# Gates of a top-k expert layer spread by a one-pass fp32r matmul of 256 columns for each token, its two halves added when they leave PSUM

### Which function is being tuned?

```python
sc = jnp.einsum('thpd,hpnd->thpn', q, subkeys)
v1, i1 = lax.top_k(sc[:, :, 0], 16); v2, i2 = lax.top_k(sc[:, :, 1], 16)
cand = (v1[..., :, None] + v2[..., None, :]).reshape(T, 8, 256)
best, pos = lax.top_k(cand, 16)
e1 = jnp.take_along_axis(i1, pos // 16, axis=-1)
e2 = jnp.take_along_axis(i2, pos % 16, axis=-1)
experts = (e1 * 128 + e2).reshape(T, 128)
gates = jax.nn.softmax(best, axis=-1).reshape(T, 128)
...
act = jax.nn.gelu(jnp.einsum('tkd,td->tk', u_tab[experts], x))
y = jnp.einsum('tk,tkd->td', gates * act, v_tab[experts])
```

### What does the change do?

The gate is split, after its softmax, into a part rounded to fp32r and the remainder, held as two columns of `sel4`; `eT` holds both, transposed. For each token VectorE writes `hotA` twice, with the high and with the low part, side by side, all one-hots as fp32r. TensorE makes one fp32r matmul of 256 columns a token, so that four tokens fill two PSUM banks; there are two such pairs where there were four single banks. ScalarE copies the high half to `gst` as before; VectorE then adds the low half to it in place (`add_low`), one spread later, and that addition frees the pair of banks.

```diff
@@ -181,9 +181,9 @@
         iF = at("iF", R1 + 26 * KB, [P, SLOTS])
         jF = at("jF", R1 + 26 * KB + 512, [P, SLOTS])
         dec = at("dec", R2 + 12 * KB, [P, SLOTS, TOPK])
-        sel3 = at("sel3", R2 + 20 * KB, [P, 3, SLOTS])
+        sel4 = at("sel4", R2 + 20 * KB, [P, 4, SLOTS])
         gsm = at("gsm", R2 + 22 * KB, [P, 4, PEER_HEADS])
-        eT = at("eT", R2 + 4 * KB, [P, 3, T])
+        eT = at("eT", R2 + 4 * KB, [P, 4, T])
 
         arow = at("arow", R2 + 24 * KB, [P, 512])
         cact = at("cact", R2 + 26 * KB, [P, DC, 32])
@@ -192,8 +192,8 @@
         assert R2 + 28 * KB <= NT
 
         gst = at("gst", R1, [P, 2, P, TB])
-        hotA = at("hotA", R2 + 12 * KB, [P, 2, 4, P])
-        hotB = at("hotB", R2 + 20 * KB, [P, 2, 4, P])
+        hotA = at("hotA", R2 + 12 * KB, [P, 2, 4, 2, P], F32R)
+        hotB = at("hotB", R2 + 20 * KB, [P, 2, 4, P], F32R)
 
         gbuf = at("gbuf", R1, [P, 2, BATCHES, BUNCH * TB])
         abuf = at("abuf", R1 + 16 * KB, [P, 2, BUNCH, T])
@@ -270,6 +270,7 @@
         eT_ready = sem("eT_ready")
         spread_mm = sem("spread_mm")
         spread_free = sem("spread_free")
+        spread_hi = sem("spread_hi")
         hot_ready = sem("hot_ready")
         sq_ready = sem("sq_ready")
         sq_added = sem("sq_added")
@@ -382,6 +383,10 @@
         def spreads(p):
             return range(-(-4 * p // 3), -(-4 * (p + 1) // 3))
 
+        def part(r, a):
+            b = 2 + 2 * (r % 2)
+            return ps[:, b:b + 2, :].rearrange("p b (t a i) -> p (b t) a i", t=2, a=2)[:, :, a, :]
+
         block = ctx.enter_context(nc.Block())
 
 
@@ -645,8 +650,8 @@
             def selected(t):
 
                 pe.wait_ge(sel_ready, t + 1)
-                for a in range(3):
-                    last = nc.tensor.transpose(ps[:, 2 + t, a * P:(a + 1) * P], sel3[:, a, :], ident)
+                for a in range(4):
+                    last = nc.tensor.transpose(ps[:, 2 + t, a * P:(a + 1) * P], sel4[:, a, :], ident)
                 last.then_inc(selT, 1)
 
             def spread(r, i):
@@ -654,8 +659,9 @@
                 pe.wait_ge(spread_free, i * SPREAD + (r + 1))
                 pe.wait_ge(hot_ready, i * SPREAD + (r + 1))
                 for j in range(4):
-                    out_t = ps[:, 2 + r % 4, j * P:(j + 1) * P]
-                    last = mm(out_t, hotB[:, r % 2, j, :], hotA[:, r % 2, j, :], start=True, stop=True)
+                    cols = slice((j % 2) * 2 * P, (j % 2 + 1) * 2 * P)
+                    last = mm(ps[:, 2 + 2 * (r % 2) + j // 2, cols], hotB[:, r % 2, j, :],
+                              hotA[:, r % 2, j].rearrange("p a i -> p (a i)"), start=True, stop=True)
                 last.then_inc(spread_mm, 1)
 
             pe.wait_ge(cact_ready, 1)
@@ -704,7 +710,7 @@
                     elif m == DC - 1:
                         last.then_inc(unit_used, 1)
 
-            pe.wait_ge(spread_free, 4 + SPREAD_LOOPS * SPREAD)
+            pe.wait_ge(spread_free, 2 + SPREAD_LOOPS * SPREAD)
             pe.wait_ge(mod_ready, SPREAD_LOOPS + 3)
             for v in range(RING):
                 value_unit(v, first=v == 0)
@@ -1081,10 +1087,10 @@
                 for t in range(TT):
                     if u == SELECTED_AT[t] - 2:
                         act.wait_ge(gx_ready, t + 1)
-                        activation(sel3[:, 2, :], sel3[:, 2, :], ACT.Exp).then_inc(gx_done, 1)
+                        activation(sel4[:, 2, :], sel4[:, 2, :], ACT.Exp).then_inc(gx_done, 1)
                     if u == SELECTED_AT[t]:
                         act.wait_ge(selT, t + 1)
-                        activation(eT[:, :, t * P:(t + 1) * P], ps[:, 2 + t, 0:3 * P].rearrange("p (a q) -> p a q", a=3),
+                        activation(eT[:, :, t * P:(t + 1) * P], ps[:, 2 + t, :].rearrange("p (a q) -> p a q", a=4),
                                    ACT.Copy).then_inc(eT_ready, 1)
 
 
@@ -1095,16 +1101,16 @@
                 if q == 0:
                     act.wait_ge(g_stored[half], i * 32 + 16 * (batch // 2 + 1))
                 act.wait_ge(spread_mm, i * SPREAD + (r + 3))
-                activation(gst[:, half, :, 4 * q:4 * q + 4].rearrange("p i t -> p t i"),
-                           ps[:, 2 + r % 4, :].rearrange("p (t i) -> p t i", t=4), ACT.Copy).then_inc(spread_free, 1)
+                activation(gst[:, half, :, 4 * q:4 * q + 4].rearrange("p i t -> p t i"), part(r, 0), ACT.Copy)\
+                    .then_inc(spread_hi, 1)
                 if q == TB // 4 - 1:
-                    act.wait_ge(spread_free, i * SPREAD + (r + 5))
+                    act.wait_ge(spread_free, i * SPREAD + (r + 3))
                     act.dma_start(gate_dram[bass.ds(i * 4 + batch, 1)].rearrange("b j n -> (b j) n"),
                                   gst[:, half].rearrange("p i t -> p (i t)")).then_inc(g_stored[half], 16)
 
             act.wait_ge(tk_done, 2 * PEER_HEADS)
             act.wait_ge(sel_ready, TT)
-            act.sem_inc(spread_free, 4)
+            act.sem_inc(spread_free, 2)
             for s in g_stored:
                 act.sem_inc(s, 16)
             with act.Fori(0, SPREAD_LOOPS) as i:
@@ -1470,7 +1476,7 @@
                     last = V.max_index(pos[:, TOPK * h + 8:TOPK * h + 16], best[:, h, 8:16], cand2[:, h])
                 if t:
                     dve.wait_ge(selT, t)
-                link(V.tensor_tensor(sel3[:, 2, :].rearrange("p (h k) -> p h k", k=TOPK), best[:, :, :],
+                link(V.tensor_tensor(sel4[:, 2, :].rearrange("p (h k) -> p h k", k=TOPK), best[:, :, :],
                                      best[:, :, 0:1].broadcast_to([P, PEER_HEADS, TOPK]), ALU.subtract))
                 V.sem_inc(gx_ready, 1)
                 V.tensor_scalar(posi[:, :], pos[:, :], 4, None, ALU.logical_shift_right)
@@ -1482,13 +1488,14 @@
                                          where[:, :].unsqueeze(2).broadcast_to([P, SLOTS, TOPK]), ALU.is_equal))
                     d4 = dec[:, :, :].rearrange("p (h k) a -> p h k a", k=TOPK)
                     link(V.tensor_tensor(d4, d4, place[v].unsqueeze(2).broadcast_to(full), ALU.mult))
-                    link(V.reduce_sum(sel3[:, v, :], dec[:, :, :], AX_X))
+                    link(V.reduce_sum(sel4[:, v, :], dec[:, :, :], AX_X))
                 dve.wait_ge(gx_done, t + 1)
-                gate = sel3[:, 2, :].rearrange("p (h k) -> p h k", k=TOPK)
+                gate = sel4[:, 2, :].rearrange("p (h k) -> p h k", k=TOPK)
                 link(V.reduce_sum(gsm[:, 0, :], gate, AX_X))
                 link(V.reciprocal(gsm[:, 1, :], gsm[:, 0, :]))
-                V.tensor_tensor(gate, gate, gsm[:, 1, :].unsqueeze(2).broadcast_to([P, PEER_HEADS, TOPK]),
-                                ALU.mult).then_inc(sel_ready, 1)
+                link(V.tensor_tensor(gate, gate, gsm[:, 1, :].unsqueeze(2).broadcast_to([P, PEER_HEADS, TOPK]), ALU.mult))
+                link(V.tensor_copy(sel4[:, 3, :].bitcast(F32R), sel4[:, 2, :]))
+                V.tensor_tensor(sel4[:, 2, :], sel4[:, 2, :], sel4[:, 3, :], ALU.subtract).then_inc(sel_ready, 1)
 
             def add_bias(dst, s, n, bias):
 
@@ -1500,6 +1507,13 @@
 
             V.sem_inc(mod_ready, 1)
             dve.wait_ge(eT_ready, TT)
+            def add_low(r, i):
+
+                dve.wait_ge(spread_hi, i * SPREAD + (r + 1))
+                where = gst[:, r // (TB // 4) % 2, :, 4 * (r % (TB // 4)):4 * (r % (TB // 4)) + 4]
+                where = where.rearrange("p i t -> p t i")
+                V.tensor_tensor(where, part(r, 1), where, ALU.add).then_inc(spread_free, 1)
+
             with dve.Fori(0, SPREAD_LOOPS) as i:
                 for r in range(SPREAD):
                     dve.wait_ge(spread_mm, i * SPREAD + (r + 1))
@@ -1508,9 +1522,15 @@
                                     four.unsqueeze(2).broadcast_to([P, 4, P]), ALU.is_equal)
                     for j in range(4):
                         tok = bass.ds(i * (4 * SPREAD) + (4 * r + j), 1)
-                        last = V.tensor_scalar(hotA[:, r % 2, j, :], iota, eT[:, 0, tok], eT[:, 2, tok],
+                        V.tensor_scalar(hotA[:, r % 2, j, 0, :], iota, eT[:, 0, tok], eT[:, 3, tok],
+                                        ALU.is_equal, ALU.mult)
+                        last = V.tensor_scalar(hotA[:, r % 2, j, 1, :], iota, eT[:, 0, tok], eT[:, 2, tok],
                                                ALU.is_equal, ALU.mult)
                     last.then_inc(hot_ready, 1)
+                    if r:
+                        add_low(r - 1, i)
+                    if r == SPREAD - 1:
+                        add_low(r, i)
                     if r == 16:
                         dve.wait_ge(ada_turned, i + ADA_EARLY)
                         add_bias(modraw[:, bass.ds(i + ADA_EARLY - 1, 1), :], ADA_EARLY - 1, 1,
```

### What did one profiled run look like?

How to read it: one execution, slowest core, us unless ns; L and a number is a source line. 1 busy time by engine, 2 the same in 40 slices (tenths; PEclk the granted TensorE clock), 3 DMA queues, 4 the chain that set the end, 5 groups by cost and what they waited for, 6 DMA issues and landing times.

```text
span 3452.9 us, 41466 instructions
## 1 busy us (share of the span) xinstructions
PE 3254.0 (94%) x14966; PEld 2584.8 (75%) x14966; DVE 1905.2 (55%) x2797; ACT 1099.3 (32%) x1524; POOL 1196.8 (35%) x490
## 2 busy tenths in 40 slices
PE   6689999999999989999999899898889998989999
PEld 4568668888888878888888678544568886868887
DVE  5548894666666525555555671778643336553333
ACT  3332233444444422222222332345322213222221
POOL 3123243333333344444444222100134443434442
PEclk9889999999999999999999999888899999999999
DMA  5022775555555565555555311100222222222222
GB/s 147 32 74 90 276 274 183 187 186 183 191 182 198 183 204 195 192 191 194 194 194 194 125 65 56 43 0 1 67 76 93 99 97 80 98 73 98 98 97 74
DMA packets 191913, 456.22 MB, mean 132 GB/s; under 512 B 11544, under 2 KB 79256, under 8 KB 189208
## 3 DMA queue, kind: packets, MB, share of 16 engines
q1 hardware_dynamic: 86688, 310.57, 26.3%
q10 hardware_dynamic: 105080, 143.66, 12.1%
HBM read 381.31 MB, written 72.88 MB: 132 GB/s over the span
## 4 chain that ended last, share of the span: by engine, by line
PE 83%; DVE 12%; ACT 2%; issue 1%; DMA 0%; ACTq 0%; SPq 0%; DVEq 0%
PE ps L494 25%; PE ps L495 25%; PE ps L496 25%; PE ps L658 3%; DVE nrm L1348 1%; PE ps L832 1%; PE ps L626 1%; DVE std L1327 1%; DVE stats L1601 1%; PE ps L814 1%; DVE Ed L1627 1%; DVE rstd L1334 1%; DVE dec L1484 1%; DVE hn_lo L1342 1%; PE ps L823 0%
## 5 line engine op out<-in xcount | busy, mean ns | idle before, releaser
L466 POOL TENSOR_TENSOR unit_lo<-unit_raw,unit_hi 128x1024 fp32r<-128x1024 f32 x486 | 1196.6, 2469 | 2229.6 <-ACT unit_hi L934 2228.5
L494 PE MATMUL ps<-hn_hi,unit_hi 128*128 128x512 f32 x2248 | 910.2, 405 | 52.4 <-DVE hn_lo L1342 31.7
L495 PE MATMUL ps<-hn_lo,unit_hi 128*128 128x512 f32 x2248 | 883.9, 393 | 0.0
L496 PE MATMUL ps<-hn_hi,unit_lo 128*128 128x512 f32 x2248 | 883.6, 393 | 0.0
L934 ACT ACTIVATE unit_hi<-unit_raw 128x1024 fp32r<-128x1024 f32 x486 | 504.6, 1055 | 661.2 <-DMA unit_raw<-w_units 498.1
L494 PEld LDWEIGHTS ps<-hn_hi,unit_hi 128*128 128x128 f32 x2248 | 426.9, 190 | 198.2 <-issue 69.9
L496 PEld LDWEIGHTS ps<-hn_hi,unit_lo 128*128 128x128 f32 x2248 | 426.8, 190 | 90.8
L495 PEld LDWEIGHTS ps<-hn_lo,unit_hi 128*128 128x128 f32 x2248 | 428.1, 190 | 85.4 <-issue 3.8
L494 PE MATMUL ps<-gp_hi,unit_hi 128*128 128x512 f32 x1024 | 399.3, 390 | 8.4 <-DVE gp_lo L1540 8.4
L495 PE MATMUL ps<-gp_lo,unit_hi 128*128 128x512 f32 x1024 | 399.2, 390 | 0.0
L496 PE MATMUL ps<-gp_hi,unit_lo 128*128 128x512 f32 x1024 | 399.1, 390 | 0.0
(11 more groups left out here) (236 smaller groups left out, 3816.6 us busy)
## 6 DMA issues: line engine op xcount, KB each, us to landing
unit_raw<-w_units SPq DMA_DIRECT2D x486, 512.0 KB, 3.3
araw<-ada_units SPq DMA_DIRECT2D x96, 512.0 KB, 6.0
act_dram<-stage ACTq DMA_DIRECT2D x32, 1024.0 KB, 6.1
gate_dram<-gst ACTq DMA_DIRECT2D x16, 2048.0 KB, 8.1
gbuf<-gate_dram ACTq DMA_DIRECT2D x32, 1024.0 KB, 6.3
abuf<-act_dram ACTq DMA_DIRECT2D x32, 1024.0 KB, 9.9
x<-x_t SPq DMA_DIRECT2D x8, 256.0 KB, 6.0
x_dram<-x ACTq DMA_DIRECT2D x1, 2048.0 KB, 8.3
```

Of the source, the lines that this page charges most:

```text
L466: nc.gpsimd.tensor_tensor(lo[:, u % RING], raw[:, u % RING], hi[:, u % RING].bitcast(F32), ALU.subtract).then_inc(lo_ready, 1)
L494: mm(dst, wh, ah, start=start, stop=False)
L495: mm(dst, wh, al, start=False, stop=False)
L496: return mm(dst, wl, ah, start=False, stop=stop)
```

### How fast was the old version?

| | |
|---|---|
| time, median of 3 runs | 3458.77 us (3450.98 to 3459.42) |
| profiled execution: time, span | 3454.71 us, 3452.9 us |
| mean granted TensorE clock | 0.965 of full speed |
| TensorE busy | 3254.0 us (94%) |
| VectorE busy | 1905.2 us (55%) |
| ScalarE busy | 1099.3 us (32%) |
| GpSimd busy | 1196.8 us (35%) |
| chain that ended last | PE 83%, DVE 12%, ACT 2%, issue 1% |

### Faster or slower?

Run time went up by 2.3%.

The changed kernel takes 3535.42 us (median, 3534.89 to 3536.2); the ratio to the kernel before is 1.0231, 95% interval 1.0219 to 1.0243. The kernel before has a median of 3456.45 us over four executions, so the change costs about 79 us; 3498 had been forecast.

A forecast was written before the change was run, and what follows sets the result against it. VectorE was to bound the spreads: 15.6 us of work plus 5.5 to 6.5 of subtractions, taken as 22 us for four spreads. The stage grows about 40 us to 704, plus 2 outside: 3498 us, between 3435 and 3555.

The forecast's parts named there:

- TensorE gains about 52 us: TensorE's spreads: four matmuls of 0.12 us replace eight fp32 passes, saving about 0.4 us a spread, 52 over 128 spreads.
- VectorE's terms: VectorE's work per spread: eight hotA about 2.1 us, hotB 0.6, interleaved addition 1.2; 15.6 us for four spreads.
- GpSimd's subtraction stops the one-hots: VectorE beside GpSimd: each unit's subtraction adds up to 2.15 us of standing still, three adding 5.5 to 6.5.
- VectorE as a steady limit, 22 us for four spreads: Stage of the spreads: VectorE's 21 to 22 us exceed TensorE's 19.1; at 22 the stage takes 704 us, about 40 more.
- Half a microsecond for fewer buffers and the wait for the copy: Spreads: fewer PSUM buffers and the addition waiting for ScalarE's copy cost perhaps another 0.5 us.
- 2 us outside the stage: Outside the stage of the spreads: a few short operations of the split add some 2 us.
- The strongest way to the other side: Spreads: subtraction hidden in VectorE's waits or beside a 0.7-us addition; TensorE remains limit, about 3415 us; faster overall 0.17.

### Why was the prediction right in direction and half in size?

The main cause: VectorE has 2.1 us more to do for each spread (four more one-hots, 1.0 us, and the addition of the low half, 1.1 us from its start to the next operation's), and GpSimd's subtraction of 2.4 us, made once for each unit of weights, still stops it when it meets a one-hot (44 times in the 96 units, some 90 us). TensorE, which never waited for VectorE in this stage, now waits 88 us for the one-hots and loses 40 us more behind those waits, about 33 of them at half clock. The matmul gives 55.5 us. Together that is 72.6 us of the stage, and some 8 come ahead of it.

- **TensorE gains about 52 us: right.** Four fp32r matmuls of 256 columns take 0.47 us of TensorE's time (1031.92 to 1032.39), a unit with one spread 5.94 us where it took 6.35. With the addition left out, the stage took 605.9 us at full clock and without a wait, 55.5 less than before, and the kernel 3407.71 us, 1.4% faster than before.

- **VectorE's terms: right.** The forecast had eight one-hots at 2.1 us, 0.6 for the other matrix, 1.2 for the addition. The one-hots start 0.26 us apart, the addition takes 1.21. An addition in the interleaved layout needs nearly twice the 0.69 us of VectorE's contiguous products of the same size, as ScalarE's copy does (1.12 us, and 0.60 for the gelu's contiguous 512).

- **GpSimd's subtraction stops the one-hots: right for one stop, too many of them.** A one-hot takes 0.34 us alone and 2.45 beside a subtraction of 2.41. With that cut to 32 of 1024 columns the one-hots took 0.36 us on the mean, TensorE's waits fell from 88.1 to 28.5 us and the time to 3449.57 us. The Trainium skill (SBUF — State Buffer, "SBUF: two separate sides") says that VectorE in its two-port modes and GpSimd share a pair of ports as an exclusive lock, held for a whole instruction; the trace agrees in the length of the stop, and no run here shows the mode of the one-hots. But the forecast let every subtraction stop VectorE, 5.5 to 6.5 us for four spreads. In the changed kernel 44 of 96 did, about 90 us in all or 2.8 us for four spreads.

- **VectorE as a steady limit, 22 us for four spreads: the step that failed, near the right size by luck.** VectorE was busy only 583 of 737 us, 18.2 us for four spreads. The stage took 22.9 (734.0 / 32), and is made up otherwise: 18.9 of TensorE's own work, 2.8 of waits, 1.25 behind the waits. VectorE works unevenly: when it is ahead it waits for ScalarE's copy (142 us in all), and the subtraction passes in that wait and beside the addition behind it, which it doesn't stop (1.14 to 1.26 us). At a pair of spreads VectorE falls behind, then meets a subtraction at every unit, needs about 5.9 us a spread (`hotB` at 858.10, 863.96, 869.89 and 875.71) against TensorE's 5.94 and cannot catch up, until the next pair makes TensorE wait 4 to 5 us. Twelve such waits cost 56.6 us. With the addition put one spread later VectorE hardly waited for the copy, was stopped by 90 of the 96 subtractions, was busy 671 of 703 us, and the kernel took 3502.68 us: there the forecast's limit was real. That the 93 us of waiting which the forecast implies (22 less TensorE's 19.1, 32 times) lie so near the measured 88.1 is luck.

- **The clock: the term that was missing.** The sum had none. After a wait of 4 us the matmuls of 512 columns start 0.43 us apart for some 3 us, and 0.23 after that; the granted clock of the stage is 0.94. The longer stage (128.1 us over the one without addition) exceeds the 88.1 us of waits by 40 us: about 33 are lost at the lower level behind the waits of more than 1 us, the rest are ends of spreads with nothing behind them to overlap. The 40 us are about the gap between the forecast and the time (37). The Trainium skill (TensorE: Matmul & The Clock Gate, "HAM oscillation — how this bites in real kernels") tells of a kernel that loses time so, since its waits for DMA let the clock fall again and again; the trace agrees, here with waits for VectorE.

- **Half a microsecond for fewer buffers and the wait for the copy: too small at one place.** At each of the three turns of the loop VectorE shows 4.0 us in which it waits for nothing that the profile shows. The addition stands in front of this turn and the next one-hots behind it, so TensorE waits 6.6 to 6.8 and then 1.46 us, 24.4 in all. With only one of the two one-hots written these were the only waits left (18.4 us; 3432.0 us). With the addition left out VectorE passed the turns without a gap, so the 4 us aren't the price of any turn: they came in every run that has the addition there.

- **2 us outside the stage: too small.** The split itself adds two operations of 0.23 and 0.29 us for each of four token tiles, about 2 us. The first copy came 8.3 us later in the changed kernel, and 7 to 13 us later in four of the other runs with the same split, 3 in one. TensorE's waits for the tiles of the split rose from 3.4 to 8.4 us ahead of the stage. Several operations there took 1 to 2 us longer beside a subtraction of GpSimd (a product of 128x128 2.24 us instead of 0.3), as some did before the change; how much of the 8 us that is was not isolated.

- **The strongest way to the other side**, that GpSimd's subtraction would fall into VectorE's waits or beside the addition, happened for about half of the subtractions; the long waits hit only every other pair. The other half of it failed: the addition takes 1.2 us, not 0.7.

Neither part that the change gave VectorE is too much alone: without the addition, or without the second one-hot, the kernel is faster than before (3407.71 and 3432.0 us). Nor is the subtraction: without the addition 94 of the 96 stopped VectorE, and TensorE never waited. It takes all three; with any one of them gone, the long waits between the turns of the loop go too, all but one. Nor is the moment of ScalarE's store a cause: issued after the next copy it left the time at 3535.62 us. What stays open is why VectorE stands still for 4 us at a turn behind the addition, and part of the 8 us ahead of the stage.

### What carries over to other kernels?

When work is moved off the limiting engine, add it up on the engine that receives it between two of the hand-overs, with the operations of a third engine that stop it, and not only as busy time over the stage: VectorE was at 79% here, and late all the same. Where the limiting engine never waited before, a wait can cost twice, once as itself and once at the lower clock behind it: here 1.5 to 2.7 us more behind each wait of 3.9 to 5.2 us, and 0.1 at most behind those of about 0.4. A wait that an engine has can be a shelter from a neighbour; taking it away may give back less than its length: 133 us less of VectorE's waiting gave the kernel 33.

### What did the runs show of the hardware that was not expected?

- Behind a wait of 4.02 us for VectorE TensorE's next six matmuls of 512 fp32r columns started 0.42 to 0.43 us apart (1063.57 to 1066.13), and then 0.23 again.
- VectorE's addition of 128x512 that reads and writes an interleaved tile (a stride of 128 bytes) takes 1.21 us, and an operation of the same size on contiguous data 0.69. 53 of these additions began inside a subtraction of GpSimd and took 1.14 to 1.26 us; a one-hot of 0.34 took 2.45 there. (With the addition one spread later, some that stood behind a stopped one-hot show up to 2.75.)
- A turn of VectorE's loop with the addition in front of it shows 4.0 us of standing still (724.92 to 728.87), which no wait in the profile explains. Without the addition the turn shows no gap.
